# A gated DeltaNet layer's recurrent heads: key and query norms as per-token scalars, 32x32 transposes on VectorE, and the next head's Gram products issued behind the state chain

## The chip, the cores and the metric

One core of a Trainium2 chip. The metric is the device time of one launch in microseconds, the median of several runs. "PE" is TensorE, "DVE" VectorE, "ACT" ScalarE, "POOL" GpSimd, "SP" SyncE.

## The reference

Two transformer-like blocks on 512 tokens of width 1024, in float32. The change touches the first mixer only, a gated DeltaNet with 8 heads (key and value width 128) in chunks. Cut to what matters:

```python
q = l2norm(q) * GDN_DK ** -0.5          # t * rsqrt(sum(t*t) + 1e-6)
k = l2norm(k)
G = cumsum(g)                           # log decay within a chunk
decay = exp(where(causal, G_i - G_j, -inf))
kk = k @ k.T
tri = where(strict, beta * kk * decay, 0) + eye
sol = triangular_solve(tri, [v * beta, k * beta * exp(G)])   # u, w
qk = (q @ k.T) * decay
# over the chunks, S the 128x128 state:
v_new = u - w @ S
o = (q * exp(G)) @ S + qk @ v_new
S = exp(G_last) * S + (k * exp(G_last - G)).T @ v_new
o = rmsnorm(o, o_norm_g) * silu(gate)
h = h + o @ w_out
```

Behind it come an MLP, the final norm of block one, and block two (short convolution, stick-breaking attention, spatial gating, an MLP, a gated embedding).

## The kernel before, in words

Every engine has its own written-out program; semaphores tie them together. Activations lie transposed, features on partitions and the 512 tokens along the free dimension, so a head's `kc`, `qc`, `vc` are 128x512 tiles of four 128-token chunks (`C` = 4; the kernel uses chunks of 128).

**Projections.** A weight unit is 1024x128. ACT copies it to a rounded half `wh` (`split_hi`, L254), DVE subtracts to get `wl` (`split_lo`, L260), and PE does 8 steps of 3 matmuls each, 128x128 by 128x512 (`unit_steps`, L285 to L287). A head needs four units (k, q, v, gate): 32 steps, 96 matmuls.

**Interleaving.** While head i's recurrence runs, PE projects head i+1. `pe_head_steps` returns a list of small recurrent steps, and `FILL` says how many projection steps PE does behind each. PE runs its queue strictly in order, so a recurrent step whose input isn't ready stops the projection behind it too. Head 0's projection runs alone first, heads 1 to 7 overlap with the next head's projection, and head 8 overlaps with the first units of the output projection (`LAST_FILL`).

**A head's recurrence.** Step `first` makes kk into `ps[0]`, qk into `ps[1]`, and transposes k and v into `ps[2]`, `ps[3]`. DVE turns kk, the decay and beta into `Lt` (L1318), the transposed strict part. The inverse T of `tri` is built by doubling the block size, levels 0 to 6: `Mb[n]` is `Lt` masked for level n (level 0 by DVE at L1320, levels 1 to 6 by POOL at L1198). `TT` is T transposed, `Ti` is T. Level n does `x(n)` (PE, `Mb[n]` by `Ti`, L400), an ACT copy to `Xs` (L836), `tx(n)` (PE, L422), and a DVE add into `Ti` (L1284). For levels 2 to 6 PE also transposes `Ti` into `ps[2]` (L405) and ACT copies the half that changed into `TT` (L839). `level1` (L392) is the first such transposition. Level 6 updates `TT` alone (L427, L1287).
Then `w` (L435) and, per chunk, `v(c)` and `os(c)`, the state chain: PE makes v_new (L442, L447), DVE copies it to `vn` (L1365), PE makes the state increment (L459) and the output (L452, L462), DVE updates `S` (L1369, L1372). `norm` (L469) is a ones-matmul for the output's rmsnorm; `pe_kq_norm` (L479, L547) is the same for the sums of squares of k and of q, each 128x512, after which ACT takes ln and exp (L924, L927) and DVE scales (`kT`, `qT`, L1395).

**DVE and ACT beside it.** DVE's program for a head is one list: decay and `Lt`, `TT`, `split_lo` of four units, `Ti`, the scaled copies `kd`, `kb`, `vb` of the transposed k and v (L1332, L1334, L1341), the updates, three 4-tap convolutions (L1269, L1273), the output tile of the previous head (`dve_output`, L1401 to L1409), the state chain. ACT's list has the `Xs` copies, the projections' evacuations (L851), silu (which needs an activation table of its own, L946) and ln/exp (another table, L920).

Of the kernel before, what the change touches and what calls it, by code (L numbers as in the profile page):

```python
# [23 lines left out]
P = 128  # L24
# [3 lines left out]
H = 8  # L28
# [66 lines left out]
def build(nc, a, out):  # L95
    ctx = ExitStack()
    with ctx:
# [34 lines left out]

        def over_chunks(m):
            return m.unsqueeze(1).broadcast_to([P, C, P])
# [5 lines left out]
        def pc(name, n=0):  # L140
# [3 lines left out]
        kc, qc, vc, sk, sq = W(0), W(1), W(2), W(3), W(4)  # L144
        kT, qT, graw, gs, grow, brow = W(5), W(6), W(7), W(8), W(9), W(10)
        dec, Lt, qkd, Mb = W(11), W(12), W(13), [W(14), W(15)]
# [7 lines left out]
        small = W(28)[:, 320:512]  # L154
        cwall = par[:, PC["conv_w"][0]:PC["conv_w"][1]].rearrange("p (x h) -> p x h", h=H)
# [15 lines left out]
        rows_in, cur_done, conv_st = sem("rows_in"), sem("cur_done"), sem("conv_steps")  # L171
        silu_d, ksq_d, kss_mm, kln, krs, kqn = (sem("silu_done"), sem("kq_squared"), sem("kq_sums"), sem("kq_ln"),
                                               sem("kq_rstd"), sem("kq_normed"))
        kk_d, qk_d, ktr_d, vtr_d = sem("kk_done"), sem("qk_done"), sem("k_transposed"), sem("v_transposed")
        darg_d, dec_d, dm_d, eg_d = sem("decay_arg"), sem("decay_exp"), sem("decay_masked"), sem("eg_done")
        lt1_d, lt_d, qkd_d, ktok_d, vb_d, qd_d = (sem("lt_half"), sem("lt_done"), sem("qkd_done"), sem("kbkd_done"),
                                                  sem("vb_done"), sem("qd_done"))
        m_d, l1_d, t_d, tt_d, x_d, xs_d, tx_d, xt_d = (sem("m_done"), sem("m1_transposed"), sem("t_updated"),
                                                       sem("tt_updated"), sem("x_done"), sem("x_copied"),
                                                       sem("tx_done"), sem("xt_done"))  # L180
# [6 lines left out]
        m0_d, tc_d = sem("m0_done"), sem("tt_copied")  # L187
# [112 lines left out]
        def _(sp):  # L300
# [12 lines left out]
            sp.wait_ge(m_d, H * (LEVELS - 1))  # L313
# [45 lines left out]
        def pe_head_steps(pe, i):  # L359

            b = i - 1

            def first():  # L370
                pe.wait_ge(kqn, i * 2 - 1)
                for c in range(C):
                    last = nc.tensor.matmul(ch(ps[0], c), ch(kT, c), ch(kT, c), start=True, stop=True)
                last.then_inc(kk_d, 1)
                pe.wait_ge(kqn, i * 2)
                for c in range(C):
                    last = nc.tensor.matmul(ch(ps[1], c), ch(kT, c), ch(qT, c), start=True, stop=True)
                last.then_inc(qk_d, 1)
                for c in range(C):
                    last = nc.tensor.transpose(ch(ps[2], c), ch(kT, c), ident)  # L380
                last.then_inc(ktr_d, 1)
                pe.wait_ge(silu_d, i * 4 - 1)
                for c in range(C):
                    last = nc.tensor.transpose(ch(ps[3], c), ch(vc, c), ident)
                last.then_inc(vtr_d, 1)

            def level1():
                pe.wait_ge(m0_d, i)
                if not isinstance(i, int) or i > 1:
                    pe.wait_ge(oln, b)  # L390
                for c in range(C):
                    last = nc.tensor.transpose(ch(ps[4], c), ch(Mb[0], c), ident)  # L392
                last.then_inc(l1_d, 1)

            def x(n):
                def step():
                    pe.wait_ge(m_d, b * 6 + n)
                    pe.wait_ge(t_d, b * 6 + n)
                    for c in range(C):
                        last = nc.tensor.matmul(ch(ps[0], c), ch(Mb[n % 2], c), ch(Ti, c), start=True, stop=True)  # L400
                    last.then_inc(x_d, 1)
                    if n > 1:

                        for c in range(C):
                            last = nc.tensor.transpose(ch(ps[2], c), ch(Ti, c), ident)  # L405
                        last.then_inc(xt_d, 1)
                return step

            def tx(n):
                def step():  # L410
                    pe.wait_ge(xs_d, b * 6 + n)

                    if n == 1:
                        pe.wait_ge(tt_d, b * 2 + 1)
                    else:
                        pe.wait_ge(tc_d, b * 5 + n - 1)
                    if n == 1:
                        pe.wait_ge(qkd_d, i)
                        pe.wait_ge(ktok_d, i)
                    if n < 6:  # L420
                        for c in range(C):
                            last = nc.tensor.matmul(halves(ch(ps[1], c), n, 0), ch(TT, c), halves(ch(Xs, c), n, 0),  # L422
                                                    start=True, stop=True)
                        last.then_inc(tx_d, 1)
                    else:
                        for c in range(C):
                            last = nc.tensor.matmul(halves(ch(ps[2], c), n, 1), ch(Xs, c), halves(ch(TT, c), n, 1),  # L427
                                                    start=True, stop=True)
                        last.then_inc(xt_d, 1)
                return step  # L430

            def w():
                pe.wait_ge(tt_d, i * 2)
                for c in range(1, C):
                    last = nc.tensor.matmul(ch(ps[1], c), ch(kb, c), ch(TT, c), start=True, stop=True)  # L435
                last.then_inc(w_d, 1)

            def v(c):
                def step():
# [9 lines left out]
                    if c > 0:  # L449
                        if c == 1:  # L450
                            pe.wait_ge(qd_d, i)
                        nc.tensor.matmul(ch(ps[5], c), S, ch(qd, c), start=True, stop=False)  # L452
                return step

            def os(c):
                def step():
                    pe.wait_ge(vn_d, b * 4 + c + 1)
                    if c < C - 1:
                        nc.tensor.matmul(ps[4][:, 0:P], ch(kd, c), ch(vn, c), start=True, stop=True).then_inc(su_d, 1)  # L459
                    if c == 0 and (not isinstance(i, int) or i > 1):  # L460
                        pe.wait_ge(o1_d, b)
                    last = nc.tensor.matmul(ch(ps[5], c), ch(vn, c), ch(qkd, c), start=(c == 0), stop=True)  # L462
                    if c == C - 1:
                        last.then_inc(o_d, 1)
                return step

            def norm():
                pe.wait_ge(osq_d, i)
                nc.tensor.matmul(ps[4][:], ones, osq, start=True, stop=True).then_inc(oss_d, 1)  # L469

            return ([first, level1] + [s for n in range(1, 7) for s in (x(n), tx(n))]
                    + [w] + [s for c in range(C) for s in (v(c), os(c))] + [norm])

        def pe_kq_norm(pe, i, n):
            if n == 0 and (not isinstance(i, int) or i > 0):
                pe.wait_ge(nw_d, i)
                pe.wait_ge(tt_d, i * 2)
            pe.wait_ge(ksq_d, i * 2 + n + 1)
            nc.tensor.matmul(ps[1 + n][:], ones, (sk, sq)[n], start=True, stop=True).then_inc(kss_mm, 1)  # L479
# [7 lines left out]
        LAST_FILL = [3, 2, 2, 0, 2, 0, 1, 0, 1, 0, 1, 0, 1, 1, 1, 1, 1, 1, 1, 1, 1, 1, 2, 4]  # L487
        assert sum(LAST_FILL) == 4 * (KT - 1)

        def pe_out_steps(pe):  # L490
# [10 lines left out]
            for unit in units[2:]:  # L501

                pe.wait_ge(tt_d, H * 2)
# [9 lines left out]
        def pe_gdn(pe, i, head, project, out_steps=None):  # L513
# [13 lines left out]
            if head:  # L527
                for at, step in enumerate(pe_head_steps(pe, i)):
                    step()
                    if project:  # L530
                        for _ in range(FILL[at]):
                            next(todo)
                        if at in KQ_AT:
                            pe_kq_norm(pe, i, KQ_AT[at])
# [3 lines left out]
            else:  # L538
                gates = dict(zip((8, 13, 22, 27), pe_gate_steps(pe)))
                for n in range(4 * KT):  # L540
# [7 lines left out]
                    if n == 4 * KT - 2:  # L548
                        pe_kq_norm(pe, i, 0)
                        pe_kq_norm(pe, i, 1)  # L550
# [273 lines left out]

        def act_gdn(act, i, head, project):
            b = i - 1
            nonfirst = not isinstance(i, int) or i > 0

            def xcopy(n):
                act.wait_ge(x_d, b * 6 + n)  # L830

                if n > 1:
                    act.wait_ge(tx_d, b * 5 + n - 1)
                elif not isinstance(i, int) or i > 1:
                    act.wait_ge(xt_d, b * 6)
                nc.scalar.activation(Xs, ps[0][:], ACT.Copy).then_inc(xs_d, 1)  # L836
                if n > 1:
                    act.wait_ge(xt_d, b * 6 + n - 1)
                    nc.scalar.activation(halves(TT, n - 1, 1), halves(ps[2][:], n - 1, 1), ACT.Copy).then_inc(tc_d, 1)  # L839

            def take(n, split=True):
# [4 lines left out]
                if n < 3:  # L846
                    if n > 0 or nonfirst:
                        act.wait_ge(conv_st, i * 12 + 4 * n)
                    else:
                        act.wait_ge(zp, 1)  # L850
                    nc.scalar.activation(xpad[:, 3:3 + T], acc[u.const % 2][:], ACT.Copy).then_inc(evac[u.const % 2], 1)  # L851
                else:
                    nc.scalar.activation(graw, acc[u.const % 2][:], ACT.Copy).then_inc(evac[u.const % 2], 1)
# [6 lines left out]
            if head:  # L860
                act.wait_ge(darg_d, i)
                nc.scalar.activation(dec, dec, ACT.Exp).then_inc(dec_d, 1)
                split_hi(act, Unit(1, i, 4))
                if not isinstance(i, int) or i > 1:
# [895 lines left out]
```

## Time and profile before

| what | value |
|---|---|
| median of 3 runs | 1476.97 us (1476.48 to 1478.43) |
| span of the profiled execution | 1476.0 us |
| PE busy | 1434.2 us, 97% |
| DVE, ACT, POOL busy | 768.0, 597.2, 95.0 us |
| head 0's projection and start | 0 to about 67 us |
| heads 1 to 8 | about 67 to 440 us |

The profiled execution's span lies 1 us under the median of the runs, and outside the span the page lists nothing. POOL works in the first mixer only; from about 445 us on the program is projections and MLPs, which the change doesn't touch.

### The profile page before, as it was taken

To read this page: it belongs to the slowest core of one execution; us is meant where nothing else is said; L and a number is where in the kernel's file an instruction comes from. 1 tells how busy PE (TensorE), PEld (TensorE's weight loads), DVE (VectorE), ACT (ScalarE), POOL (GpSimd) and SP (SyncE) were. 2 spreads that over 40 slices of the span, in tenths; PEclk is the share of its full clock that TensorE was granted. 3 is DMA by queue.
4 is the path that set the end of the run, shared out by engine and by line. 5 is a ranking of instruction groups with operands and counts; after the bars stand their busy time and mean duration, and the time that the engine had idled before them with its cause. 6 is when DMAs were issued, how large, how long until landed. Compare 5 with 4: busy or idle time off the path is not lost.

```text
span 1476.0 us, 19046 instructions
## 1 busy us (share of the span) xinstructions
PE 1434.2 (97%) x6953; PEld 1167.8 (79%) x6953; DVE 768.0 (52%) x1108; ACT 597.2 (40%) x884; POOL 95.0 (6%) x67
## 2 busy tenths in 40 slices
PE   6799999999988999999999999999999999999998
PEld 3688888888777888888888777777888888888887
DVE  6756767676636434434346553445644343434555
ACT  4443445435434423323144554455443241322442
POOL 6112211122100000000000000000000000000000
PEclk9999999999999999999999999999999999999999
DMA  4221121212113332333333412112433233332323
GB/s 156 53 52 57 50 71 43 57 57 57 57 47 114 90 111 86 100 97 102 97 88 100 143 57 58 57 57 57 143 97 103 86 102 98 91 108 85 99 83 103
DMA packets 42338, 124.36 MB, mean 84 GB/s; under 512 B 3952, under 2 KB 12592, under 8 KB 41776
## 3 DMA queue, kind: packets, MB, share of 16 engines
q1 hardware_dynamic: 33472, 117.35, 26.9%
q10 hardware_dynamic: 8816, 6.33, 1.6%
q8 instruction: 34, 0.56, 0.2%
q14 instruction: 16, 0.13, 0.0%
HBM read 119.43 MB, written 4.23 MB: 84 GB/s over the span
## 4 chain that ended last, share of the span: by engine, by line
PE 91%; DVE 3%; ACT 2%; issue 1%; DMA 1%; POOL 1%; ACTq 0%; SPq 0%; DVEq 0%; POOLq 0%
PE acc L285 24%; PE acc L287 24%; PE acc L286 24%; PE ps L400 3%; PE ps L422 2%; PE ps L625 1%; PE ps L609 1%; PE ps L641 1%; PE ps L405 1%; ACT wh L254 1%; PE ps L479 1%; POOL work L1181 1%; PE ps L462 1%; PE ps L469 1%; DVE wl L260 1%
## 5 line engine op out<-in xcount | busy, mean ns | idle before, releaser
L285 PE MATMUL acc<-xh,wh 128*128 128x512 f32 x976 | 402.2, 412 | 0.0
L287 PE MATMUL acc<-xh,wl 128*128 128x512 f32 x976 | 381.9, 391 | 0.0
L286 PE MATMUL acc<-xl,wh 128*128 128x512 f32 x976 | 380.8, 390 | 0.0
L260 DVE TENSOR_TENSOR wl<-raw,wh 128x1024 fp32r<-128x1024 f32 x208 | 254.8, 1225 | 74.7 <-ACT wh L254 71.6
L254 ACT ACTIVATE wh<-raw 128x1024 fp32r<-128x1024 f32 x208 | 217.5, 1050 | 179.4 <-DMA raw<-in_weights 167.9
L285 PE MATMUL acc<-yh,wh 128*128 128x512 f32 x656 | 260.0, 396 | 17.0 <-DVE yl L1637 11.5
L286 PE MATMUL acc<-yl,wh 128*128 128x512 f32 x656 | 257.3, 392 | 0.0
L287 PE MATMUL acc<-yh,wl 128*128 128x512 f32 x656 | 257.1, 392 | 0.0
L287 PEld LDWEIGHTS acc<-xh,wl 128*128 128x128 f32 x976 | 183.5, 188 | 39.6
L285 PEld LDWEIGHTS acc<-xh,wh 128*128 128x128 f32 x976 | 184.2, 189 | 36.6 <-issue 5.2
L286 PEld LDWEIGHTS acc<-xl,wh 128*128 128x128 f32 x976 | 184.3, 189 | 36.2 <-issue 4.3
L285 PEld LDWEIGHTS acc<-yh,wh 128*128 128x128 f32 x656 | 124.2, 189 | 46.6 <-DVE wl L260 11.2
L1418 DVE TENSOR_TENSOR h<-acc,h 128x512 f32<-128x512 f32 x78 | 53.9, 691 | 182.4 <-PE acc L287 182.4
L287 PEld LDWEIGHTS acc<-yh,wl 128*128 128x128 f32 x656 | 124.3, 190 | 26.3
L286 PEld LDWEIGHTS acc<-yl,wh 128*128 128x128 f32 x656 | 124.4, 190 | 25.4 <-issue 0.2
L976 ACT ACTIVATE work<-work 128x512 f32<-128x512 f32 x64 | 40.5, 632 | 240.3 <-DVE work L1453 240.3
L1453 DVE SCALAR_TENSOR_TENSOR work<-acc,work 128x512 f32<-128x512 f32 x64 | 44.3, 692 | 93.4 <-PE acc L287 86.4
L1198 POOL TENSOR_TENSOR work<-work,cst 128x512 f32<-128x512 f32 x48 | 70.7, 1472 | 306.8 <-DVE work L1318 218.4
L1456 DVE TENSOR_TENSOR yl<-work,yh 128x512 fp32r<-128x512 f32 x64 | 44.3, 693 | 87.3 <-ACT yh L978 87.3
L836 ACT ACTIVATE work<-ps 128x512 f32<-128x512 f32 x48 | 28.8, 599 | 148.6 <-PE ps L400 148.6
L1273 DVE SCALAR_TENSOR_TENSOR work<-xpad,work 128x512 f32<-128x512 f32 x72 | 63.3, 879 | 2.3
L400 PEld LDWEIGHTS ps<-work 128*128 128x128 f32 x384 | 46.9, 191 | 19.3 <-issue 18.8
(232 smaller groups left out, 1324.1 us busy)
## 6 DMA issues: line engine op xcount, KB each, us to landing
raw<-in_weights SPq DMA_DIRECT2D x208, 512.0 KB, 3.6
work<-rows ACTq DMA_DIRECT2D x16, 256.0 KB, 7.0
h<-in_xT SPq DMA_DIRECT2D x4, 512.0 KB, 6.5
proj<-work ACTq DMA_DIRECT2D x2, 1024.0 KB, 4.6
work<-proj SPq DMA_DIRECT2D x2, 1024.0 KB, 6.6
outT<-h SPq DMA_DIRECT2D x8, 256.0 KB, 3.2
cst<-in_cst SPq DMA_DIRECT2D x1, 640.0 KB, 3.8
work<-in_pT SPq DMA_DIRECT2D x1, 512.0 KB, 5.4
```

The lines of the kernel that those rows point to most:

```text
L254: nc.scalar.activation(wh[u.const % 4][:], raw[u.const % 2][:], ACT.Copy).then_inc(hi_done, 1)
L260: nc.vector.tensor_tensor(wl[u.const % 4][:], raw[u.const % 2][:], wh[u.const % 4][:].bitcast(F32), ALU.subtract).then_inc(lo_done, 1)
L285: nc.tensor.matmul(dst[:], hi, mh[:, k, :], start=(n == 0), stop=False)
L286: nc.tensor.matmul(dst[:], hi, ml[:, k, :], start=False, stop=False)
L287: mm = nc.tensor.matmul(dst[:], lo, mh[:, k, :], start=False, stop=(n == KT - 1))
L400: last = nc.tensor.matmul(ch(ps[0], c), ch(Mb[n % 2], c), ch(Ti, c), start=True, stop=True)
L976: nc.scalar.activation(hs, hr, ACT.Square).then_inc(hid_sq, 1)
L1198: nc.gpsimd.tensor_tensor(c3(Mb[n % 2]), c3(Lt), over_chunks(ch(cst, n)), ALU.mult).then_inc(m_d, 1)
L1273: nc.vector.scalar_tensor_tensor(out=buf, in0=xpad[:, j:j + T], scalar=tap(j), in1=buf, op0=ALU.mult, op1=ALU.add).then_inc(conv_st, 1)
L1418: nc.vector.tensor_tensor(h[:, m, :], accumulator(u)[:], h[:, m, :], ALU.add).then_inc(evac[b], 1)
L1453: nc.vector.scalar_tensor_tensor(out=hr, in0=acc[b][:], scalar=0.0, in1=rstd, op0=ALU.max, op1=ALU.mult).then_inc(evac[b], 1)
L1456: nc.vector.tensor_tensor(yl[:, n, :], hs, yh[:, n, :].bitcast(F32), ALU.subtract).then_inc(yl_done, 1)
```

## The change

Norms. k and q are no longer scaled as tiles. kk and qk are made from raw `kc`, `qc`. The inverse squared norm of k per token is a column (`rho`), from a square of the transposed k (ACT) and a DVE reduction (`next_knorm`). It goes into `Lt` and, as `rhoc`, into `vn`; its root goes into the scale of `vb`. q's norm moves into the output's rmsnorm: its square is added to the squared output (`dve_osum`) before the ones-matmul. Both `pe_kq_norm` matmuls, their ln/exp and the two tile scalings go.

T. The PE transposes of `level1` and levels 2 to 6 go, and ACT's copies to `TT`. DVE transposes 32x32 blocks instead: `Ti` from `TT` once, `TT` from `Ti` after levels 1 to 4, two small ones after level 5. Level 6 is done on 64x64 blocks (64 rows, 64 columns).

Order. After `w` PE transposes the next head's k, behind `v(0)` it makes the next head's kk, behind `os(0)` its qk; v is transposed at the start of the head. `norm` of head i runs behind `x(2)` of head i+1. DVE makes the next head's decay product behind level 6, the norm in the state chain, and `Lt` and the level-0 mask after it.

Engines. The decay's difference goes from DVE to ACT (`act_decay`), `kd`, `kb` and `vb` from DVE to ACT. The level-1 mask goes from POOL to DVE, level 6 needs none; POOL does levels 2 to 5 for each head, 2 to 4 with nothing to wait for but `Lt` (each has a buffer of its own).

The diff, cut to its core:

```diff
-        kT, qT, graw, gs, grow, brow = W(5), W(6), W(7), W(8), W(9), W(10)
-        dec, Lt, qkd, Mb = W(11), W(12), W(13), [W(14), W(15)]
+        Mb = {1: W(5), 2: W(6), 3: W(14), 4: W(15), 5: W(5)}
...
-            def level1():
...
                 def step():
...
                     last.then_inc(x_d, 1)
-                    if n > 1:
-
-                        for c in range(C):
-                            last = nc.tensor.transpose(ch(ps[2], c), ch(Ti, c), ident)
-                        last.then_inc(xt_d, 1)
+                    if n == 2 and past:
+                        pe_norm(pe, b)
...
             def w():
-                pe.wait_ge(tt_d, i * 2)
+                pe.wait_ge(tt_d, i * 7)
                 for c in range(1, C):
                     last = nc.tensor.matmul(ch(ps[1], c), ch(kb, c), ch(TT, c), start=True, stop=True)
                 last.then_inc(w_d, 1)
+                if project:
+                    pe_ktr(pe, i)
...
-        FILL = [5, 2, 2, 1, 2, 1, 2, 1, 2, 1, 2, 1, 2, 1, 0, 1, 1, 1, 1, 0, 1, 0, 1, 1]
-        KQ_AT = {18: 0, 19: 1}
+        FILL = [3, 2, 2, 1, 2, 2, 2, 2, 2, 2, 2, 2, 1, 1, 1, 1, 1, 1, 1, 0, 1, 0]
...
-        LAST_FILL = [3, 2, 2, 0, 2, 0, 1, 0, 1, 0, 1, 0, 1, 1, 1, 1, 1, 1, 1, 1, 1, 1, 2, 4]
+        LAST_FILL = [2, 1, 1, 1, 1, 1, 1, 1, 1, 1, 1, 1, 1, 1, 1, 1, 1, 1, 1, 1, 1, 2, 4]
...
@@ ACT, head 0 @@
+                act.wait_ge(xl_done, KT)
+                act_ksq(act, 0)
+                silu(vc, 12, v_silu)
+                act.preload_act_table_set(LN_EXP)
+                act.wait_ge(g_dma, 16)
+                act_rows(act, 0)
+                act_decay(act, 0)
...
@@ ACT, end of a head @@
             xcopy(6)
             if project:
                 take(2, split=False)
+                act.wait_ge(qd_d, i)
+                nc.scalar.activation(eg, grow, ACT.Exp).then_inc(eg_d, 1)
+                silu(kc, 4, k_silu)
+                act_nw(act, i)
+                silu(qc, 8, q_silu)
+                act_ksq(act, i)
+                silu(vc, 12, v_silu)
...
@@ POOL @@
+                for n in range(2, 6):
+                    if n == 5:
+                        pool.wait_ge(x_d, b * 6 + 1)
                     nc.gpsimd.tensor_tensor(c3(Mb[n]), c3(Lt), over_chunks(ch(cst, n)), ALU.mult).then_inc(m_d, 1)
...
@@ DVE, start of a head @@
+            nc.vector.tensor_copy(tcur.unsqueeze(2), tab5[:, :, bass.ds(b, 1)]).then_inc(tcur_d, 1)
+            dve.wait_ge(m0_d, i)
+            nc.vector.tensor_tensor(c3(TT), c3(M0), over_chunks(ident), ALU.add).then_inc(tt_d, 1)
+            nc.vector.tensor_tensor(c3(Mb[1]), c3(Lt), over_chunks(ch(cst, 1)), ALU.mult).then_inc(m1_d, 1)
+            dve.wait_ge(tt_d, b * 7 + 1)
+            nc.vector.transpose(Ti, TT).then_inc(t_d, 1)
...
@@ DVE, state chain @@
+                nc.vector.tensor_scalar(ch(vn, c), ch(ps[3], c), rhoc[:, c:c + 1], None, ALU.mult).then_inc(vn_d, 1)
...
+                    if c == 1:
+                        next_knorm()
+                    if c == 2:
+                        split_lo(dve, Unit(4, i, 4))
+            if project:
+                next_lt()
+                next_m0()
```

`next_lt` is four `scalar_tensor_tensor` operations of 128x128 (`ps[0]` by `rho` by `M0`), `next_m0` one 128x512 mask product, `next_knorm` a 128x512 reduction and two operations on four columns, `next_decay` two 128x512 products.

## Rows read from the trace of the kernel before

**Rows 1.** The page: busy time of each engine.

```profile
PE 1434.2 (97%) x6953; PEld 1167.8 (79%) x6953; DVE 768.0 (52%) x1108; ACT 597.2 (40%) x884; POOL 95.0 (6%) x67
```

**Rows 2.** Timeline of PE in heads 4 and 5: start, duration, instructions, idle before.

```profile
211.90 1.05 PE L400 MATMUL ps<-work 128*128 128x128 f32 x8
212.71 0.47 PE L285 MATMUL acc<-xh,wh 128*128 128x512 f32 x1
...
216.36 1.13 PE L400 MATMUL ps<-work 128*128 128x128 f32 x8 [0.43 <-DVE work L1284]
217.33 0.60 PE L405 MATMUL ps<-kept,work 128*128 128x128 f32 x4
217.68 0.48 PE L285 MATMUL acc<-xh,wh 128*128 128x512 f32 x1
...
243.62 1.02 PE L479 MATMUL ps<-work,kept 128*128 128x512 f32 x2
...
263.39 1.13 PE L400 MATMUL ps<-work 128*128 128x128 f32 x8 [0.43 <-DVE work L1284]
```

**Rows 3.** Timeline of DVE and of POOL at the start of a head.

```profile
207.46 0.69 DVE L1320 TENSOR_TENSOR work<-work,cst 128x512 f32<-128x512 f32 x1
...
208.67 1.19 DVE L1324 TENSOR_TENSOR work<-work,kept 128x512 f32<-128x512 f32 x1
209.78 1.21 DVE L260 TENSOR_TENSOR wl<-raw,wh 128x1024 fp32r<-128x1024 f32 x1
...
216.13 1.12 DVE L1341 TENSOR_SCALAR work<-ps,work 128x128 f32<-128x128 f32 x4
...
207.59 1.72 POOL L1198 TENSOR_TENSOR work<-work,cst 128x512 f32<-128x512 f32 x1 [26.95 <-DVE work L1318]
```

**Rows 4.** Timeline of DVE before head 1.

```profile
9.92 9.79 DVE L1637 SCALAR_TENSOR_TENSOR yl<-h,par,yh 128x512 fp32r<-128x512 f32 x6 [0.38 <-ACT yh L1137]
...
26.48 0.81 DVE L1269 TENSOR_SCALAR work<-xpad,work 128x512 f32<-128x512 f32 x1
...
38.02 0.49 DVE L1269 TENSOR_SCALAR work<-xpad,work 128x512 f32<-128x512 f32 x1
```

**Rows 5.** Busy time of all engines in a stretch (PE, PEld, DVE, ACT, POOL, clock).

```profile
9.92:19.71 9.79, 6.87 (x19) 3.46 (x18) 9.79 (x7) 7.30 (x13) 8.92 (x7) 1.00 0.45 174
```

**Rows 6.** Timeline of ACT at the end of a head.

```profile
237.05 0.60 ACT L851 ACTIVATE xpad<-acc 128x512 f32<-128x512 f32 x1 [0.95 <-PE acc L287]
...
239.77 1.28 ACT L946 ACT_TABLE_LOAD   x1
```

**Rows 7.** Timeline of PE: starts after its longer waits.

```profile
67.36 1.10 PE L392 MATMUL ps<-kept,work 128*128 128x128 f32 x4 [3.52 <-DVE work L1320]
...
445.45 0.47 PE L285 MATMUL acc<-yh,wh 128*128 128x512 f32 x1 [2.25 <-DVE h L1418]
...
460.06 0.47 PE L285 MATMUL acc<-yh,wh 128*128 128x512 f32 x1 [1.84 <-DVE h L1418]
```

**Rows 8.** PE's busy time and granted clock in stretches behind those waits.

```profile
68.00:71.40 3.40, 3.40 (x14) 0.58 0.13 12
...
446.20:449.60 3.40, 3.40 (x10) 0.51 0.92 339
460.40:463.80 3.40, 3.40 (x17) 1.00 0.01 2
```

**Rows 9.** Timeline around the start of head 1: DVE, ACT's queue, PE.

```profile
50.78 3.38 DVE L1301 SCALAR_TENSOR_TENSOR xl<-work,par,xh 128x512 fp32r<-128x512 f32 x5
...
54.59 0.43 ACTq L823 DMA_DIRECT2D work<-rows  x1
...
70.87 1.13 PE L400 MATMUL ps<-work 128*128 128x128 f32 x8
```

**Rows 10.** Timeline of PE in head 8, two successive levels.

```profile
411.98 1.13 PE L400 MATMUL ps<-work 128*128 128x128 f32 x8 [0.61 <-DVE work L1284]
...
415.96 1.13 PE L400 MATMUL ps<-work 128*128 128x128 f32 x8 [0.72 <-DVE work L1284]
```

More of the change, by code:

```diff
@@ L131, in ch5, with tc @@
             return ap[:, n * T:(n + 1) * T]
+        def tc(table, c):
+            return tcur[:, table * C + c:table * C + c + 1]
         def over_chunks(m):
@@ L357, in pe_gate_steps, with pe_ktr, pe_kk, pe_qk @@
             return [mm, tr, cum, row]
[L359 to L382 removed]
+        def pe_ktr(pe, h):
+            pe.wait_ge(k_silu, h + 1)
+            for c in range(C):
+                last = nc.tensor.transpose(ch(ps[2], c), ch(kc, c), ident)
+            last.then_inc(ktr_d, 1)
+        def pe_kk(pe, h):
+            for c in range(C):
+                last = nc.tensor.matmul(ch(ps[0], c), ch(kc, c), ch(kc, c), start=True, stop=True)
+            last.then_inc(kk_d, 1)
+        def pe_qk(pe, h):
+            pe.wait_ge(q_silu, h + 1)
+            if not isinstance(h, int) or h > 0:
+                pe.wait_ge(nw_d, h)
+            for c in range(C):
+                last = nc.tensor.matmul(ch(ps[1], c), ch(kc, c), ch(qc, c), start=True, stop=True)
+            last.then_inc(qk_d, 1)
+        def pe_norm(pe, i):
+            pe.wait_ge(osum_d, i)
+            pe.wait_ge(s_d, i * 3)
+            nc.tensor.matmul(ps[4][:], ones, osq, start=True, stop=True).then_inc(oss_d, 1)
+        def pe_head_steps(pe, i, project):
+            b = i - 1
+            past = not isinstance(i, int) or i > 1
+            def vtr():
+                pe.wait_ge(v_silu, i)
+                if past:
+                    pe.wait_ge(vn_d, b * 4)
                 for c in range(C):
@@ L464, in step @@
                         last.then_inc(o_d, 1)
+                    if c == 0 and project:
+                        pe_qk(pe, i)
                 return step
             def norm():
[L468 to L479, printed above, removed]
-        FILL = [5, 2, 2, 1, 2, 1, 2, 1, 2, 1, 2, 1, 2, 1, 0, 1, 1, 1, 1, 0, 1, 0, 1, 1]
-        KQ_AT = {18: 0, 19: 1}
+                pe_norm(pe, i)
+            return ([vtr] + [s for n in range(1, 7) for s in (x(n), tx(n))]
+                    + [w] + [s for c in range(C) for s in (v(c), os(c))] + ([] if project else [norm]))
+        FILL = [3, 2, 2, 1, 2, 2, 2, 2, 2, 2, 2, 2, 1, 1, 1, 1, 1, 1, 1, 0, 1, 0]
         assert sum(FILL) == 4 * KT
         OUT_AHEAD = ((4, 5), (5,), (5,), (), (), (), (2,), (2,))
-        LAST_FILL = [3, 2, 2, 0, 2, 0, 1, 0, 1, 0, 1, 0, 1, 1, 1, 1, 1, 1, 1, 1, 1, 1, 2, 4]
+        LAST_FILL = [2, 1, 1, 1, 1, 1, 1, 1, 1, 1, 1, 1, 1, 1, 1, 1, 1, 1, 1, 1, 1, 2, 4]
         assert sum(LAST_FILL) == 4 * (KT - 1)
@@ new lines, in act_gdn @@
+            xcopy(2)
+            if project:
+                take(0)
+            xcopy(3)
+            if past:
+                act_onorm(act, b)
+            xcopy(4)
+            if project:
+                take(1)
+                act_decay(act, i)
+            xcopy(5)
+            act.wait_ge(vtr_d, i)
+            act.wait_ge(bsk_d, i)
+            if past:
+                act.wait_ge(v_d, b * 4)
+            for c in range(C):
+                ins = nc.scalar.activation(ch(vb, c), ch(ps[3], c), ACT.Copy, scale=bsk[:, c:c + 1])
@@ new lines, in act_gdn @@
+            ins.then_inc(vb_d, 1)
+            if project:
+                split_hi(act, Unit(4, i, 4))
+            else:
+                for n in range(2, 4):
+                    split_hi(act, Unit(U_OUT1 + n))
+            xcopy(6)
+            if project:
+                take(2, split=False)
+                act.wait_ge(qd_d, i)
+                nc.scalar.activation(eg, grow, ACT.Exp).then_inc(eg_d, 1)
+                silu(kc, 4, k_silu)
+                act_nw(act, i)
+                silu(qc, 8, q_silu)
+                act_ksq(act, i)
+                silu(vc, 12, v_silu)
@@ L928, in act_gdn @@
[L928 to L937 removed]
+                act_knorm(act, i)
```

470 lines of the change are left out of this document (247 added, 223 removed).

## The prediction

> **What bounds the kernel now.** I read the page first: PE is busy for 1434 of 1476 us [rows 1], so the time is PE's work plus the moments in which its queue stands. Then PE's timeline over one head of the recurrent stage. The start of `x(2)` comes again after 263.39 - 216.36 = 47.03 us [rows 2]; within that PE waits 0.43 us before `x(2)` and some 0.2 us in the state chain, so about 46.4 us is work, 32 projection steps and the recurrence between them. Last the timelines of DVE, POOL and ACT around the places that the change rearranges. DVE's and ACT's durations cost nothing now, because PE has projection steps behind every link of the chain. The change takes work from PE, and it also moves that cover about; both have to be counted.
>
> **What PE loses per head.** (a) A group of four `x` products takes 0.81 us up to the projection step behind it (211.90 to 212.71). With the transposes it is 217.68 - 216.36 = 1.32 us [rows 2], so each transposition costs 0.50 us, five of them 2.5 us. `level1` is four more, about 0.35 us (217.33 to 217.68) plus 0.08 us (its first matmul lasts 0.47 to 0.48 us, the others 0.39) for one more switch back to the long matmuls: 0.44. (b) The two ones-matmuls of `pe_kq_norm` last 1.02 us each [rows 2]; a group is followed by the next about 0.2 us before its end (1.05 against 0.81 in the first two rows), so 0.86 each, 1.7 in all. (c) `x(6)` and `tx(6)` on 64x64 blocks: between nothing and half of their 1.6 us; I take 0.3, since before too a product with half the columns cost nearly as much. Together 4.95 us per head. The rest on PE (k and v transposes, kk, qk, norm) only moves.
>
> **What it adds: three waits per head.**
>
> *At `x(1)`, the largest.* Behind the last `os` PE has `vtr` and three projection steps, about 0.4 + 2.15 us, so with `os` itself it wants `x(1)` 2.8 us after `vn(3)` is ready. Seven steps stood there before. DVE now does in that time, each waiting for the one before: four chunk products of `next_lt` (four such from PSUM take 1.12 us [rows 3]), the level-0 mask (0.69), `TT` (0.69 if alone), the level-1 mask (0.69), and a 32x32 transposition of 128x512. No row shows such a transposition. From below the nearest is a one-source operation of 128x512, 0.49 us, from above the 1.21 us of a 128x1024 subtraction [rows 3, 4]; I take 0.7, the price of a 128x512 operation at one element per cycle like L1320.
> The Trainium skill, page "VectorE: DVE Perf Modes", section "The three transpose paths", gives 311 ns for 128x128 in bf16; four of those would be 1.24 us, an estimate by that page, and would lengthen this wait by 0.5 us.
> On top comes POOL. Its first mask starts 0.13 us after `Lt`, as before, and lasts 1.72 us instead of about 1.3, because it starts under DVE's own mask; and L1324, a sum of two SBUF tiles issued while POOL works, takes 1.19 instead of 0.69 us [rows 3]. So the two exclude each other. Before, POOL had one mask to do there; now it has three with nothing to wait for. What two queues of such operations do to each other stands in the first 20 us: DVE is busy for all of 9.79 us with six L1637 operations, 1.63 us each where a product of two 128x512 tiles costs 0.69 alone [rows 3], and POOL for 8.92 us of it [rows 4, 5]. They take turns, although the six are independent. So `TT` ends 2.4 us after `Lt` (208.67 + 1.19 against 207.46 less the 0.03 us of its semaphore), the level-1 mask one turn of 1.64 us later, the transposition 0.7 later. From `vn(3)`: 1.05 + 2.4 + 1.64 + 0.7 + 0.06 = 5.85 us; the wait is 5.85 - 2.8 = 3.0 us. Bounds: no exclusion at all gives 1.0, exclusion only for `TT` gives 2.0, one more turn 4.3.
>
> *At the next head's k transposes, behind `w`.* They wait for silu of `kc`. ACT comes to it from the end of unit 2 by a copy (0.5 to the next start), the exp `eg` (0.6), a table load (1.28) and silu (0.6), with gaps 3.2 us [rows 6]. PE meanwhile has `tx(6)`, one step and `w`, 0.55 + 0.78 + 0.7 = 2.0 us. Wait 1.2 us. Queued behind it are kk, v and the state chain.
>
> *In the state chain.* `next_knorm` (0.7 + 0.2 + 0.2 us) stands in DVE's list before `vn(2)`, and `split_lo` of the next unit, 1.2 us [rows 3], before `vn(3)`. Walking both lists, `os(2)` waits 0.35, the second product of `v(3)` 0.25 and `os(3)` 0.25 us: 0.85, between 0.3 and 1.5.
>
> Elsewhere two projection steps now stand behind `tx(n)`. DVE's list there (add, transposition, and in turn `split_lo`, a convolution and the output tile) fits between the products with 0 to 0.5 us to spare, so I cost it at nothing; if a transposition took 1.2 us, that cover would be gone in three or four levels, about 1.2 us per head. The operations moved to ACT (`kd`, `kb`, `vb`, the decay) lie in its idle time; ACT was busy 40% of the span [rows 1]. SP's queue isn't touched but for the wait before the second constants.
>
> Per head: -4.95 - 0.6 (old waits) + 3.0 + 1.2 + 0.85 = -0.5 us; seven periods from `x(1)` of head 1 to that of head 8: -3.5.
>
> **The ends.** Head 1. ACT's square of the transposed k waits for the last `xl` tile, 54.16 us (50.78 + 3.38), then come square, silu, table load and only then the DMAs of the decay rows: at 56.7 instead of 54.59 us [rows 9], 2.1 later. Decay and `Lt` then take 0.45 us more, and `x(1)` comes 2.4 + 1.64 + 0.75 = 4.8 us after `Lt` instead of 4.3 (70.87 - 66.57; `Lt` is 0.79 us before 67.36 [rows 7, 9]). Sum +3.1 us. All of it shows, because PE is already waiting for these rows now. Head 8: a level's pitch is 415.96 - 411.98 = 3.98 us with one projection step and 0.7 us of waiting [rows 10]; with two steps and no transposes about 3.5. With the moved `norm` (0.9 us more here) and one fill fewer at the start that gives 2.7 us less up to `w`, and the extra sum before the last norm costs 0.25: -2.5 us.
>
> **The clock.** After a wait of 3.52 us PE had 0.58 of its clock for 3.4 us, after one of 2.25 us 0.51; after one of 1.84 us it kept all of it [rows 7, 8]. These are the 1.2 and 2.4 GHz levels. A wait of 3.0 us at `x(1)` lies on the side that falls. A fall costs about 1.4 us (3.4 us at half speed, some of it in the wait). I take it for 80% of seven heads, 7.8 us, and 1 us more at head 1.
> The Trainium skill, page "TensorE: Matmul & The Clock Gate", section "HAM oscillation — how this bites in real kernels", says that waits repeated in a loop can make a kernel pay for the return to full clock each time; by that rule all seven heads would pay, 9.8 us instead of 7.8.
>
> **Sum.** -3.5 + 3.1 - 2.5 + 8.8 = +5.9 us on the profiled 1476.0 us, 1481.9; the median of the runs is 1.0 us above the span: 1483.
>
> **Rivals.**
> *Forecast, chance 0.42:* turns at the port and a falling clock, 1483, by itself 1478 to 1489.
> *The clock holds, 0.13:* the same without 8.8 us: 1474.
> *The waits are short, faster, 0.25:* DVE keeps its place before POOL when two of its operations follow each other. For it speaks that L260, right behind L1324, was not delayed (209.78, 1.21 us), but POOL had nothing queued then; against it the 9.79 us. `x(1)` waits 2.0 us, the clock holds mostly: 7 x (-1.5) + 2.1 - 2.5 = -11, 1466; with no exclusion at all 1459. It decides at a wait of about 2 us, below which no fall followed.
> *DVE's list is the bound, 0.15:* a wide transposition costs 1.2 us, or the small copy `tcur` ahead of `TT` takes a turn too. For the latter speaks that L1269, with one SBUF source, took 0.81 us while POOL worked and 0.49 without [rows 4]. Either adds 1.2 to 1.3 us per head: 8 x 1.25 = 10, 1493.
> The Trainium skill, page "SBUF — State Buffer", section "Who interferes with whom", names copies and `tensor_scalar` among those that take the shared pair; by that rule this rival's second form holds, and the trace's 0.81 us agrees.
> *Anything else, 0.05.*
>
> **Range and chances.** Below 1464 lies part of the no-exclusion case (0.07), above 1494 half of the DVE-bound one (0.10): 1464 to 1494. A change within 0.2%, 3 us, is about what a measurement of this kernel can't tell from none. Faster: 0.23 of the short waits, 0.06 of the holding clock, 0.03 of the rest, 0.32. Same: 0.06 of the holding clock, 0.09 of the forecast's low end, 0.02 of the short waits, 0.17. Slower: 0.51.
>
> **What would show it.** Right: in PE's timeline a wait of about 3 us before `x(1)` of each head with DVE as releaser, one of 1.2 us before the k transposes with ACT, POOL busy without a gap for its three masks, granted clock below 1.0 in slices of the stage, PE's busy time some 35 to 40 us lower at equal clock. Wrong: `x(1)` starting within 2 us of PE's readiness, two DVE operations between two POOL masks, a clock of 1.00 throughout, or DVE without idle time between levels 2 and 5.

## The result, and the profile after

The changed kernel takes 1485.8 us, the median of 4 runs (1485.33 to 1486.73), against 1477.7 us (1476.48 to 1479.38) of the kernel before in the same session: a ratio of 1.0053, 95% interval 1.0041 to 1.0066. It is slower by 8 us, as forecast (1483, within 1464 to 1494). Its profiled execution spans 1484.1 us.

The page of the changed kernel: the busy time that answers to [rows 1], the granted clock over the span, the chain that ended last, and the group of the `x` products (L413 is L400 of before).

```profile
PE 1416.4 (95%) x6729; PEld 1149.3 (77%) x6729; DVE 782.4 (53%) x1116; ACT 599.4 (40%) x940; POOL 77.7 (5%) x51
...
PEclk9799999999999999999999999999999999999999
...
PE 87%; DVE 6%; issue 3%; ACT 2%; DMA 1%; POOL 1%; DVEq 0%; SPq 0%; ACTq 0%; POOLq 0%
...
L413 PE MATMUL ps<-work 128*128 128x128 f32 x320 | 50.2, 307 | 31.7 <-DVE work L1425 31.2
```

PE is busy 18 us less (though at a lower clock in places) and the kernel still lasts 8 us longer, so the span gained 26 us in which PE stands. 31.2 us of standing lie before the `x` products, released by the new 32x32 transposition L1425. 12.0 of them are head 1's, where PE stood before too and whose `x(1)` comes no later than it did (70.68 against 70.87); 19.2 are new.

PE's timeline at the end of head 3 and in head 4, of the changed kernel; it answers to [rows 2].

```profile
212.23 0.39 PE L294 MATMUL acc<-xh,wl 128*128 128x512 f32 x1
215.18 1.94 PE L413 MATMUL ps<-work 128*128 128x128 f32 x8 [2.56 <-DVE work L1425]
...
245.89 0.66 PE L370 MATMUL ps<-kept,work 128*128 128x128 f32 x4 [0.82 <-ACT work L896]
...
263.24 2.07 PE L413 MATMUL ps<-work 128*128 128x128 f32 x8 [2.58 <-DVE work L1425]
```

A head lasts 263.24 - 215.18 = 48.06 us, where it was 47.03. Two waits are new: 2.56 us before `x(1)`, for DVE, and 0.82 us before the next head's k transposes, for silu on ACT. And the eight `x` matmuls last 1.94 us where they lasted 1.05 to 1.13. The windows behind three of the waits (length, PE busy, clock, DMA share, GB/s), as [rows 8]; the last two lie in the part that the change doesn't touch:

```profile
216.20:219.60 3.40, 3.40 (x16) 0.62 0.46 72
468.00:471.40 3.40, 3.40 (x10) 0.51 0.00 0
452.80:456.20 3.40, 3.40 (x16) 1.00 0.94 324
```

The first is the clock falling to its lower level (1.2 GHz) behind the wait at `x(1)`; 0.62 is the mean of a stretch that lies partly at either level. The same stretch behind `x(1)` of heads 2 to 8 has 0.55 to 0.72, so every head falls.

DVE's and POOL's timelines between `vn(3)` and `x(1)` of head 4, the place of [rows 3]:

```profile
209.19 1.12 DVE L1389 SCALAR_TENSOR_TENSOR work<-ps,work 128x128 f32<-128x128 f32 x4
210.35 0.69 DVE L1396 TENSOR_TENSOR work<-work,cst 128x512 f32<-128x512 f32 x1
210.96 1.28 DVE L1420 COPY work<-work 128x20 f32 x1
212.16 0.68 DVE L1422 TENSOR_TENSOR work<-work,kept 128x512 f32<-128x512 f32 x1
212.76 1.75 DVE L1423 TENSOR_TENSOR work<-work,cst 128x512 f32<-128x512 f32 x1
214.43 0.70 DVE L1425 STREAM_TRANSPOSE work<-work 128x512 f32<-128x512 f32 x1
...
210.39 5.24 POOL L1249 TENSOR_TENSOR work<-work,cst 128x512 f32<-128x512 f32 x3 [40.14 <-DVE work L1389]
```

POOL starts its three masks right after `Lt` and is busy for 5.24 us without a gap. In that time DVE gets two delays of about a microsecond: the copy `tcur` of 20 columns lasts 1.28 us, and the level-1 mask 1.75 instead of 0.69.

**Where the 8.1 us of the span came from.** To `x(1)` of head 1, at 70.68: -0.2. The seven periods from there to `x(1)` of head 8, at 407.03: 336.35 us against 328.89 before, +7.5. From there to the wait in the output units (452.04, formerly 445.45): -0.7. The rest, 1032.1 against 1030.6: +1.5.

### The profile page after: what moved, and what is told of

It is laid out like the page before. It is cut to its first block, busy times and chain, and to the rows that moved or that the text cites. A ratio compares the mean times of both kernels' runs of the same rounds, so it can differ in the third digit from the quotient of the medians.

```text
span 1484.1 us, 18713 instructions
## 1 busy us (share of the span) xinstructions
PE 1416.4 (95%) x6729; PEld 1149.3 (77%) x6729; DVE 782.4 (53%) x1116; ACT 599.4 (40%) x940; POOL 77.7 (5%) x51
## 4 chain that ended last, share of the span: by engine, by line
PE 87%; DVE 6%; issue 3%; ACT 2%; DMA 1%; POOL 1%; DVEq 0%; SPq 0%; ACTq 0%; POOLq 0%
PE acc L292 24%; PE acc L294 24%; PE acc L293 24%; PE ps L413 3%; PE ps L433 2%; PE ps L633 1%; PE ps L617 1%; PE ps L649 1%; DVE work L1319 1%; DVE wl L267 1%; POOL work L1237 1%; ACT L896 1%; DVE work L1389 1%; DMA work<-rows 0%; PE ps L476 0%
## 5 line engine op out<-in xcount | busy, mean ns | idle before, releaser
L1556 DVE TENSOR_TENSOR yl<-work,yh 128x512 fp32r<-128x512 f32 x64 | 44.3, 692 | 87.3 <-ACT yh L1034 87.3
L413 PE MATMUL ps<-work 128*128 128x128 f32 x320 | 50.2, 307 | 31.7 <-DVE work L1425 31.2
L413 PEld LDWEIGHTS ps<-work 128*128 128x128 f32 x320 | 45.8, 214 | 40.8 <-DVE work L1425 18.2
L877 ACT ACTIVATE work<-ps 128x512 f32<-128x512 f32 x40 | 23.9, 598 | 117.8 <-PE ps L413 117.8
L1249 POOL TENSOR_TENSOR work<-work,cst 128x512 f32<-128x512 f32 x32 | 53.4, 1686 | 320.4 <-DVE work L1389 307.7
```

What stands on the lines that cost most here:

```text
L413: last = nc.tensor.matmul(ch(ps[0], c), ch(Mb[n], c), ch(Ti, c), start=True, stop=True)
L1249: nc.gpsimd.tensor_tensor(c3(Mb[n]), c3(Lt), over_chunks(ch(cst, n)), ALU.mult).then_inc(m_d, 1)
L1556: nc.vector.tensor_tensor(yl[:, n, :], hs, yh[:, n, :].bitcast(F32), ALU.subtract).then_inc(yl_done, 1)
```

## The experiments

All kernels are the changed one with one edit, or with the edits that are named. Each was timed against the kernel before on the same chip (1477.5 to 1478.2 us).

**e1, POOL's masks later.** Is it POOL that delays DVE at the head's start?

```diff
@@ POOL, before the masks @@
+                pool.wait_ge(t_d, b * 6 + 1)
                 for n in range(2, 6):
```

> The changed kernel, but POOL starts its masks of a head only when DVE has made the first transposition of it, so that nothing competes with DVE's small copy, the level-1 mask and the rest of the chain to x(1). Theory (the turns with POOL lengthen the chain, and the long wait drops the clock): the copy falls from 1.28 to about 0.15 us and the level-1 mask from 1.75 to 0.69, the wait at x(1) from 2.6 to about 0.5 us, the clock stays up, 3.3 to 3.7 us less per head: about 1458 to 1462 us. Rival (DVE's list as a whole is the bound, and the masks' turns only move to split_lo and the sum behind the transposition, so x(2) waits instead): less than 8 us gained, 1478 or more.

Measured: 1480.37 us (1476.92 to 1482.07), ratio 1.0015 (1.0005 to 1.0025). PE's, DVE's and POOL's timelines in that kernel:

```profile
207.68 1.16 PE L413 MATMUL ps<-work 128*128 128x128 f32 x8 [0.44 <-DVE work L1426]
...
214.61 1.53 PE L413 MATMUL ps<-work 128*128 128x128 f32 x8 [2.10 <-DVE work L1335]
...
210.25 2.30 DVE L267 TENSOR_TENSOR wl<-raw,wh 128x1024 fp32r<-128x1024 f32 x1
...
212.48 1.74 DVE L1496 TENSOR_TENSOR work<-work 128x512 f32<-128x512 f32 x1
...
207.70 5.97 POOL L1250 TENSOR_TENSOR work<-work,cst 128x512 f32<-128x512 f32 x4 [40.72 <-DVE work L1426]
```

The wait at `x(1)` is down to 0.44 us, so the rest of it was POOL's. But now POOL does four masks in a row and takes its turns from what DVE does next: two small copies, then `split_lo`, which lasts 2.30 instead of 1.21 us, and a sum, 1.74 instead of 0.69, and `x(2)` waits 2.10 us. The mechanism at `x(1)` held, my gain of some 25 us didn't: the rival was right, the wait had moved by one level. Behind these waits of 2.10 us the clock fell in three heads (0.55 to 0.65) and held in the three others, so this kernel pays for some falls too: its periods are 46.7 us without one and 48.1 with one.

**e2, another `FILL`.** Three more projection steps ahead of `x(1)`, taken from behind levels 2, 3 and 5.

```diff
-        FILL = [3, 2, 2, 1, 2, 2, 2, 2, 2, 2, 2, 2, 1, 1, ...
+        FILL = [6, 2, 2, 1, 1, 2, 1, 2, 2, 2, 1, 2, 1, 1, ...
```

> The changed kernel with three projection steps moved from behind tx(2), tx(3), tx(5) to before x(1), which then stands behind six steps instead of three. Theory (PE lacks cover at x(1), and the levels have some to spare): the wait at x(1) falls from 2.6 to about 0.6 us, the clock stays up, and the levels with one step behind tx give back 0.1 to 0.4 us each: 1.5 to 2.5 us less per head, 1468 to 1475 us. Rival (DVE's list between the levels has no slack, so each moved step comes back as a wait there): 1483 or more.

Measured: 1466.31 us (1465.99 to 1468.68), ratio 0.9929 (0.9912 to 0.9945). The head's period is 45.10 us, `x(1)` waits 0.56 us, `x(3)` 0.64. That is a little better than I had expected. The same work in another order makes the change a gain: of DVE's 5 us at the head's start PE waits for 0.56 us, once it has something to do meanwhile. In heads 2 to 7 the clock doesn't fall either.

**e3, useless matmuls in the wait.** How much of the loss is the clock? Five 128x256 matmuls of the identity, whose result nobody reads, keep PE at work before `x(1)` of heads 2 to 8.

```diff
@@ x(1) @@
+                        if past:
+                            pe.wait_ge(s_d, b * 3)
+                        for _ in range(5):
+                            nc.tensor.matmul(ps[4][:, 0:256], ident, keep[:, 0:256], start=True, stop=True)
```

> The changed kernel with five matmuls of no use (128x128 by 128x256, float32, about 0.43 us each) before x(1) of each head, so that PE is busy in most of the 2.6 us in which it waits; the work that counts is the same. Theory (the fall of the clock behind that wait costs about 1.2 us per head): the granted clock stays at 1.0 in the heads, x(1) takes 0.81 instead of 1.6 us, 7 to 9 us less in all: 1477 to 1479 us. Rival (the fall costs nothing, since PE would wait for DVE anyway): 1485 to 1486 us.

Measured: 1475.22 us (1472.96 to 1476.57), ratio 0.9983 (0.9973 to 0.9992). PE's timeline, and the window behind the first of these starts:

```profile
213.62 1.16 PE L417 MATMUL ps<-work 128*128 128x128 f32 x8 [0.41 <-DVE work L1429]
...
260.06 1.16 PE L417 MATMUL ps<-work 128*128 128x128 f32 x8 [0.41 <-DVE work L1429]
```

```profile
214.60:218.00 3.40, 3.40 (x21) 1.00 0.72 97
```

DVE's chain is as it was, the clock stays at full speed (1.00), and the period is 46.44 instead of 48.02 us: one fall costs 1.6 us. The gain of 10.6 us isn't all theirs, though. In the profiled executions it is 9.9 us: 8.6 in the seven periods, 0.8 in head 8 and 1.6 behind the heads, where no dummy stands (more on that part below), less 1.0 because head 1's `x(1)` came at 71.72 instead of 70.68, though both kernels do the same up to there. Without the falls at `x(1)` the changed kernel would be about level with the kernel before.
The Trainium skill, page "TensorE: Matmul & The Clock Gate", section "HAM oscillation — how this bites in real kernels", says that waits repeated in a loop make a kernel pay each time; in the changed kernel, all seven heads did pay, in e4 three of seven.

**e4, silu of k ahead of the copies.** ACT does `eg` before `Xs` of level 6, and silu of `kc` before the evacuation of unit 2.

```diff
-            xcopy(6)
             if project:
-                take(2, split=False)
                 act.wait_ge(qd_d, i)
                 nc.scalar.activation(eg, grow, ACT.Exp).then_inc(eg_d, 1)
+            xcopy(6)
+            if project:
                 silu(kc, 4, k_silu)
+                take(2, split=False)
```

> The changed kernel with the exp eg and the silu of k ahead of ACT's copy of the v projection, so that the silu's table load no longer stands between the end of the unit and PE's transposes of k. Theory: the wait of 0.8 us before the k transposes goes, in seven heads 5 to 6 us: about 1480 us. Rival (the state chain behind it waits for nw, w or DVE instead): 1484 to 1486 us.

Measured: 1474.06 us (1472.97 to 1475.82), ratio 0.9977 (0.9967 to 0.9986): 11.7 us less than the changed kernel, where 5 to 6 were to be had from the wait of 0.82 us, which is gone. The rest is in PE's timeline at three successive `x(1)`, and the windows behind them:

```profile
211.24 1.16 PE L413 MATMUL ps<-work 128*128 128x128 f32 x8 [2.56 <-DVE work L1426]
...
256.63 1.17 PE L413 MATMUL ps<-work 128*128 128x128 f32 x8 [2.57 <-DVE work L1426]
...
303.61 1.16 PE L413 MATMUL ps<-work 128*128 128x128 f32 x8 [2.57 <-DVE work L1426]
```

```profile
212.30:215.70 3.40, 3.40 (x21) 1.00 0.49 66
257.70:261.10 3.40, 3.40 (x13) 0.51 0.58 125
304.60:308.00 3.40, 3.40 (x21) 1.00 0.71 89
```

The same wait, to 0.01 us, was followed by a fall in one head and by none in the next, and the periods alternate: 45.39 and 46.98 us. Their difference, 1.59 us, is the price of a fall once more. Of heads 2 to 8 three fall here instead of seven; head 8 keeps its clock behind 3.56 us of waiting. Why the earlier silu leads to fewer falls, no run shows.

**e5, the transposes back on PE.** e3, with the four PE transposes of levels 2 to 6 written into `ps[2]` again and not read. What did they cost?

```diff
@@ x(n), n > 1 @@
+                        pe.wait_ge(ktok_d, i)
+                        for c in range(C):
+                            nc.tensor.transpose(ch(ps[2], c), ch(Ti, c), ident)
```

> The kernel e3_dummy (clock held up by useless matmuls before x(1)), and on PE again the transposes of Ti after the x products of levels 2 to 6, whose results nothing reads: the work that the change took from PE in its part (a), put back. Base 1475.2 us. Theory (PE's work is what the time follows once the clock holds): 0.5 us per level, 2.5 us per head, 17 to 20 us more: 1492 to 1495. Rival (DVE's list sets the pace of the levels, so work taken from PE there is worth little): under 9 us more, below 1484.

Measured: 1489.3 us (1488.05 to 1491.62), ratio 1.0079 (1.0063 to 1.0096), 14.1 us over e3, less than expected, but far above what the rival gave. PE's timeline at level 2:

```profile
271.81 1.05 PE L417 MATMUL ps<-work 128*128 128x128 f32 x8
272.70 0.60 PE L426 MATMUL ps<-kept,work 128*128 128x128 f32 x4
273.14 1.02 PE L389 MATMUL ps<-work,kept 128*128 128x512 f32 x2
```

The four transposes of a level take 273.14 - 272.70 = 0.44 us of the queue at most, and the period grew from 46.44 to 48.39 us, 0.39 us for each of five levels. In [rows 2] I had read 1.32 us from the start of `x(2)` to the next step and taken off 0.81, the pitch of a group of `x` behind running work. But `x(2)` stood behind a wait there, and such a group takes 0.9 us (268.05 - 267.14 in e5), as the first matmul after a wait is longer. The transposes' own rows there, 217.33 to 217.68, say 0.35.

**e6, POOL's masks one at a time.** Each mask waits for the level that is two before it, so that POOL never has a queue.

```diff
@@ POOL @@
                 for n in range(2, 6):
+                    pool.wait_ge(t_d, b * 6 + n - 1)
```

> The changed kernel, with each POOL mask tied to its own level: the mask of level n waits for DVE's transposition or update n-1 (level 2 for the first transposition, level 3 for upd(1) and so on), so that there is never a queue of masks to take turns with. In e1_pool_late the four masks in a row took four turns from DVE's copies, split_lo and sum and x(2) waited 2.1 us. Theory (it is the queue of masks and not their number that costs): the wait at x(1) stays at 0.4 us, that at x(2) falls below 1.2 us, no fall of the clock, a period of 44.0 to 44.8 us instead of 48.0: 1456 to 1464 us. Rival (each turn costs wherever it falls, since DVE has no slack): 1472 or more.

Measured: 1456.64 us (1456.55 to 1457.85), ratio 0.9864 (0.9847 to 0.9880). PE's timeline at two successive `x(1)`, DVE's and POOL's before the first:

```profile
203.16 1.16 PE L413 MATMUL ps<-work 128*128 128x128 f32 x8 [0.45 <-DVE work L1426]
...
247.45 1.16 PE L413 MATMUL ps<-work 128*128 128x128 f32 x8 [0.42 <-DVE work L1426]
...
201.08 0.18 DVE L1421 COPY work<-work 128x20 f32 x1
201.19 0.69 DVE L1423 TENSOR_TENSOR work<-work,kept 128x512 f32<-128x512 f32 x1
201.80 0.69 DVE L1424 TENSOR_TENSOR work<-work,cst 128x512 f32<-128x512 f32 x1
...
203.19 1.27 POOL L1250 TENSOR_TENSOR work<-work,cst 128x512 f32<-128x512 f32 x1 [29.19 <-DVE work L1426]
```

The copy takes 0.18 us, both tile operations 0.69, POOL's own mask 1.27. The period is 44.29 us, 3.77 less than in the changed kernel: 2.15 from the wait, 1.6 from the clock. One added wait on POOL, an engine with 5% of the span busy, is worth 29 us: 24.3 in the seven periods, 2.3 at head 1's start and 1.1 in head 8, and 1.6 behind the heads, where nothing was changed.

**e7 and e8, together.** e7 is e2 with e4. e8 is e6 with e4 and a `FILL` between the two (`[4, 2, 2, 1, 2, 2, 2, 2, 2, 2, 1, 2, 1, ...]`).

> e2_fill and e4_ksilu together. e2_fill has 45.10 us per head with the clock at 1.0, of them 0.8 us before the k transposes. If the two waits are independent the period is 44.3 us, 7 x 0.8 = 5.7 us below e2_fill: 1460 to 1461 us. If the earlier silu only moves the wait to the state chain: 1465 to 1467 us.

> The staged masks, the earlier silu, and four projection steps before x(1) (one taken from behind tx(5)). By the account of the waits (PE's work per head 42.3 us, 0.5 us of waits in the state chain, 0.3 to 0.8 us at x(1) and x(2)) the period is 43.1 to 43.6 us against 47.0 before and 48.0 as changed: 1449 to 1455 us. If DVE's list is the bound by now, 44.5 us or more per head: 1460 or more.

Measured: e7 1458.56 us (1457.65 to 1461.76), ratio 0.9880 (0.9864 to 0.9897). e8 1447.6 us (1445.78 to 1448.08), ratio 0.9797 (0.9781 to 0.9813), the fastest, 30 us under the kernel before and 38 under the changed one. Both came out a little below their theory. e7's period is 44.07 us, for 44.3 expected, so its two waits are independent. From the page of e8 and from its PE timeline:

```profile
PE 1401.3 (97%) x6729; PEld 1138.9 (79%) x6729; DVE 772.3 (53%) x1116; ACT 599.6 (41%) x940; POOL 65.2 (5%) x51
```

```profile
199.56 1.07 PE L413 MATMUL ps<-work 128*128 128x128 f32 x8
...
242.15 1.05 PE L413 MATMUL ps<-work 128*128 128x128 f32 x8
```

No wait stands at either start, and a head lasts 42.59 us. PE's busy time is 33 us under that of before, at a granted clock of 1.00 in heads 2 to 8 (0.94 in head 1): that is what the change takes off PE, 4.1 us for each of 8 heads, where the prediction had 35 to 40 us.

**e9, the small copy elsewhere.** Is the copy delayed because it is a copy, or because it comes first after POOL has started?

```diff
             if past:
                 dve.wait_ge(ktok_d, b)
-            nc.vector.tensor_copy(tcur.unsqueeze(2), tab5[:, :, bass.ds(b, 1)]).then_inc(tcur_d, 1)
@@ both lines now behind nc.vector.transpose(Ti, TT) @@
+            nc.vector.tensor_copy(tcur.unsqueeze(2), tab5[:, :, bass.ds(b, 1)]).then_inc(tcur_d, 1)
```

> The changed kernel, with one small operation elsewhere: the copy of 20 columns (tcur), which DVE does between the level-0 mask and the TT addition and which lasts 1.28 us there, comes after the 32x32 transposition instead. My theory: what waits for POOL is whichever DVE operation comes first after POOL has started; without the copy the TT addition waits its turn in the copy's place (it would last about 1.2 us, as the same addition did in the kernel before), the level-1 mask takes the next turn as now, and the wait at x(1) stays at 2.4 to 2.6 us: 1484 to 1487 us. Rival: the copy is excluded because it is a copy, and a sum of two tiles isn't; then the wait falls by 1.1 to about 1.4 us, no clock fall follows it, and seven heads gain 2.7 us each: 1465 to 1468 us.

Measured: 1486.68 us (1484.25 to 1488.62), ratio 1.0057 (1.0037 to 1.0076), as the changed kernel. DVE's timeline, and PE's `x(1)`:

```profile
211.19 0.69 DVE L1396 TENSOR_TENSOR work<-work,cst 128x512 f32<-128x512 f32 x1
211.91 1.67 DVE L1419 TENSOR_TENSOR work<-work,kept 128x512 f32<-128x512 f32 x1
213.51 1.74 DVE L1420 TENSOR_TENSOR work<-work,cst 128x512 f32<-128x512 f32 x1
...
215.93 1.85 PE L413 MATMUL ps<-work 128*128 128x128 f32 x8 [2.48 <-DVE work L1422]
```

The sum `TT`, 0.68 us behind the copy, now lasts 1.67: it takes the turn that the copy had taken. Between these two kinds of operation it makes no difference here; the number of turns is two in both kernels.

## Why the prediction was right, point by point

**The work taken from PE: 4.0 us per head, predicted 4.95.** 48.02 less the waits (2.57, 0.82 and about 0.6 in the state chain) and a fall (1.59) leaves 42.4 us of work, against 46.4 before. Two sizes were off. A transposition was worth 0.39, not 0.50 (e5), so five of them 0.55 less. And the 64x64 products of level 6 saved nothing: their groups are followed by the next instruction 0.85 us after their start. I had 0.3 for them, my own bound from below was right. The 1.7 us of the two ones-matmuls and the 0.44 of `level1` have no run of their own; they fit the total.

**The wait at `x(1)`: 2.57 us, predicted 3.0.** The chain behind `Lt` came out nearly to the tenth. From the end of `Lt` at 210.3 to `x(1)` at 215.18 are 4.9 us, predicted 4.8: `TT` ended 2.5 us after `Lt` (2.4), the mask took 1.67 to the next start (1.64), the transposition 0.70 (0.7, and not the 1.24 us of the estimate beside it). But it was the copy that took the first turn and not `TT`, so two delays came about as I had counted them, one of them by another operation; e9 shows that it makes no difference. My rival of a copy that takes a turn more had the copy right and the sum wrong. PE got there 0.5 us later after `vn(3)` than I had it (3.3 us, from the start of `os(3)` at 209.33 to 212.62), hence the shorter wait. That DVE and POOL take turns at the head's start, as I had concluded from the 9.79 us of six operations [rows 4, 5], is shown by e1, e6 and e9; on those six operations themselves there is no experiment.

**The k transposes: 0.82 us, predicted 1.2.** The order of events on ACT was right, and with the silu ahead the wait is gone (e4).

**The state chain: about 0.6 us, predicted 0.85.** Read from the starts of three groups, 0.28, 0.16 and 0.16 us late; without an experiment of its own.

Per head without the clock that is -4.0 - 0.6 + 2.6 + 0.8 + 0.6 = -0.6 us, predicted -0.5. Its parts were each off by up to 1.0 us, and cancel.

**The clock: some 12 us, predicted 8.8.** Six of the seven periods had a fall of 1.59 us (9.5). The first had about 1.9, the excess that it has in e6, where it lasts 114.57 - 68.40 = 46.17 against 44.29 us; I had 1 for it. Head 8 was 0.8 us shorter in e3 without its fall. I had taken 1.4 us and 80% of the heads; it was 1.6 and all of them. That not every head has to fall behind such a wait shows in e4, where with the same 2.57 us they keep their clock in turn. Nor is the boundary that I drew at about 2 us a sharp one, as e1's waits of 2.10 us show with three falls in six heads.

**Head 1: -0.2 us, predicted +3.1. This step failed.** I let the DMAs of the decay rows go after the table load in ACT's program. ACT's timeline, and its queue's, before head 1 of the changed kernel, to be held against [rows 9]:

```profile
53.25 0.99 ACTq L831 DMA_DIRECT2D work<-rows  x2
...
54.37 1.28 ACT L914 ACT_TABLE_LOAD   x1
...
61.15 1.28 ACT L844 ACTIVATE work<-work 128x128 f32<-128x128 f32 x4 [5.50 <-DMA work<-rows]
```

The issue is at 53.25, 1.3 us earlier than before and not 2.1 later, though it stands behind the load in the list of ACT: the engine's queue had gone on to it while the computing part still had square, silu and load ahead. About 1.0 us is another thing: the last `xl` tile was done at 53.20, where I had taken the 54.16 of before. `x(1)` then came 4.8 us after `Lt`, as predicted. The -0.2 itself is loose by about a microsecond: in e2 and e3, which do the same up to there, `x(1)` of head 1 came at 71.49 and 71.72, with 70.68 here.

**Head 8: -0.7 us, predicted -2.5.** 0.8 of it is the fall at its `x(1)`, counted above. The other 1.0 us lies before `w`. The levels came 3.52 to 3.64 us apart, for the 3.5 that I had (one has the moved norm besides), so little of it is there; some of it is level 6, which saved nothing (3.39 us from `x(6)` to `w`), and the rest has no run. **After it: +1.5 us, predicted nothing.** It is one more fall of the clock. Behind the wait of 2.25 us [rows 7] the clock fell before (0.51) and didn't now (1.00, at 452.8); PE so comes early to the next wait, which is 3.31 instead of 1.84 us, and there it falls (0.51, at 468.0) where before it held. The ten other profiles fall into three groups. The kernel before and e6 fall behind the first of the two waits (0.51, 0.63) and need 1030.5 us from there to the end; that fall costs nothing, as the second wait is shorter by as much. e1, e2, e3 and e7 fall behind neither (1.00 both times) and need 1030.4 to 1030.5. e4, e5, e8 and e9 fall behind the second, like the changed kernel, and need 1032.0 to 1032.2. Which of them an execution gets, nothing here settles, and 1.6 us of any comparison hang on it.

So the forecast came out at 1483 for 1485.8 with two errors, +3.3 at head 1 and -3 for the clock, that cancel, and smaller ones of both signs; that it came so near is luck. What decided the sign was right and is shown: the turns with POOL make the wait (e6), and with PE at work during that wait the clock doesn't fall (e3). Without the turns, and so without the wait and the falls, the change would have been a gain of 21 us.

## What to carry to other kernels

A change that takes work from the engine that sets the time is only worth what its new waits leave: count the chain at the place where the cover was taken away, and look at the granted clock behind each new wait. An engine that is 5% busy can cost nearly 2% of the time if it has several operations queued at the moment at which another is on the path; give it one at a time, just ahead of need. And before a reordered kernel is judged, try the fill again (e2) and the order of the helpers (e4): here these decide between 0.5% slower and 2.0% faster.

## What the runs showed of the hardware

- DVE and POOL, both on SBUF tiles: a DVE operation that had to wait for a POOL mask lost about 1.0 us, be it a sum of 128x512 (1.67 for 0.69 us) or a copy of 20 columns (1.28 for 0.18); a copy of 12 columns lost 0.7 (0.88 for 0.15, e6). Yet `TT` right behind the waiting copy went through in 0.68 us, so the two lost one turn together. The 32x32 transposition, which has one SBUF source, took its 0.70 us at 214.43 while POOL's third mask ran. POOL's own mask takes 1.27 us alone and 1.75 in turns.
- The clock's fall isn't a function of the wait's length alone: behind 2.56 or 2.57 us it was 1.00, 0.51 and 1.00 in three heads of e4, behind 2.25 us 0.51 in the kernel before, behind 2.22 us 1.00 in the changed one, behind 2.10 us 0.55 to 0.65 in three heads of e1 and 1.00 in three, and behind 3.56 us 0.64 in head 8 of e2 and 1.00 in that of e4. From head 2 on, no fall was seen behind 2.00 us and less.
- Eight matmuls on 64x64 blocks in fp32 take PE as long as on whole ones (0.85 us for a group), and a 32x32-block transposition of 128x512 fp32 takes DVE 0.70 us.
- A DMA in ACT's program was issued before the computing instructions that stand ahead of it were done: at 53.25 us, with the table load ahead of it at 54.37 to 55.65.
